# w_out's first piece split around the wait for the group norm: attention rows ahead of it, RWKV rows behind it

**Profile.** One profiled execution on the slowest core, in us unless ns is written; L12 is line 12 of the kernel. 1 busy time (PEld: TensorE's weight loads), 2 busy tenths in 40 slices (PEclk: granted clock), 3 DMA queues, 4 the chain that ended last, 5 costly groups with the idle time before them and its releaser, 6 DMA issues.

```text
span 1663.5 us, 20347 instructions
## 1 busy us (share of the span) xinstructions
PE 1535.4 (92%) x8398; PEld 790.2 (48%) x8399; DVE 356.5 (21%) x659; ACT 293.3 (18%) x456; POOL 34.5 (2%) x81
## 2 busy tenths in 40 slices
PE   5998798759999999999999999999999999999998
PEld 3885585643333333333333333333333686788543
DVE  2253550332121111111211112121111233300002
ACT  2223412021121211121111111111121233100000
POOL 5000020000000000000000000000000000000000
PEclk9999998867999999999999999999999999999999
DMA  9524702635999999999999999999999922444420
GB/s 354 189 87 177 253 3 102 269 145 209 428 428 428 428 429 429 428 428 429 429 429 428 429 429 429 429 429 429 429 429 428 378 101 102 149 153 151 154 101 26
DMA packets 75037, 503.22 MB, mean 303 GB/s; under 512 B 5278, under 2 KB 8496, under 8 KB 50416
## 3 DMA queue, kind: packets, MB, share of 16 engines
q1 hardware_dynamic: 72240, 498.22, 73.0%
q10 hardware_dynamic: 2752, 4.34, 0.7%
HBM read 501.49 MB, written 1.05 MB: 302 GB/s over the span
## 4 chain that ended last, share of the span: by engine, by line
PE 68%; DMA 25%; DVE 4%; ACT 2%; issue 1%; SPq 0%; ACTq 0%; DVEq 0%
DMA ring<-in_w_gate_up 23%; PE psum L1001 16%; PE psum L1037 9%; PE psum L1247 6%; PE psum L1262 5%; PE psum L587 5%; PE psum L1069 3%; PE psum L524 3%; PE psum L965 3%; PE psum L949 2%; PE psum L899 2%; PE psum L1204 2%; PE psum L1272 2%; DMA ring<-in_w_ada 1%; PE psum L994 1%; PE psum L1219 1%
## 5 line engine op out<-in xcount | busy, mean ns | idle before, releaser
L1001 PE MATMUL psum<-ring,work 128*64 128x512 f32 x2048 | 458.2, 598 | 43.8 <-DMA ring<-in_w_gate_up 43.8
L1001 PEld LDWEIGHTS psum<-ring,work 128*64 128x64 f32 x2048 | 140.7, 137 | 359.9 <-issue 270.4
L1037 PE MATMUL psum<-ring,work 128*64 128x512 f32 x1024 | 226.8, 595 | 1.6
L1972 DVE TENSOR_SCALAR work<-psum 128x512 f32<-128x512 f32 x32 | 22.1, 692 | 637.4 <-PE psum L1001 637.4
L1037 PEld LDWEIGHTS psum<-ring,work 128*64 128x64 f32 x1024 | 71.3, 137 | 136.6 <-issue 130.1
L1525 ACT ACTIVATE work<-work 128x512 f32<-128x512 f32 x32 | 20.1, 629 | 441.3 <-DVE work L1972 441.3
L1247 PE MATMUL psum<-xT,ring 128*128 128x256 f32 x448 | 96.9, 379 | 0.0
L1247 PEld LDWEIGHTS psum<-xT,ring 128*128 128x128 f32 x448 | 85.0, 190 | 11.5
L587 PE MATMUL psum<-hT,ring 128*128 128x256 f32 (+1 forms) x368 | 82.1, 385 | 2.8 <-ACT hT L1337 2.8
L1262 PE MATMUL psum<-ring 128*128 128x512 f32 x192 | 82.6, 592 | 0.0
L587 PEld LDWEIGHTS psum<-hT,ring 128*128 128x128 f32 (+1 forms) x368 | 69.5, 190 | 15.7 <-ACT hT L1337 3.2
(11 more groups left out here) (414 smaller groups left out, 1279.4 us busy)
## 6 DMA issues: line engine op xcount, KB each, us to landing
ring<-in_w_gate_up SPq DMA_DIRECT2D x128, 2048.0 KB, 32.0
ring<-in_w_down SPq DMA_DIRECT2D x72, 2048.0 KB, 35.3
ring<-in_w_ada SPq DMA_DIRECT2D x12, 2048.0 KB, 10.9
ring<-in_w_up SPq DMA_DIRECT2D x8, 2048.0 KB, 7.7
ring<-in_w_in SPq DMA_DIRECT2D x6, 2048.0 KB, 11.4
ring<-in_w_out SPq DMA_DIRECT2D x4, 2048.0 KB, 7.9
ring<-in_w_in_sb SPq DMA_DIRECT2D x4, 2048.0 KB, 22.6
ring<-in_w_mem_kv SPq DMA_DIRECT2D x1, 2048.0 KB, 8.9
```

Source lines behind the costliest of these rows:

```text
L1001: ins = mm(B(1 + u)[CAP * h:CAP * (h + 1), :], xe[:, k % 4, k // 4, :], w[:, k % 2, c0:c0 + 512], start=False, stop=k == KT - 1)
L1037: last = mm(B(3)[CAP * h:CAP * (h + 1), :], act[:, k % 4, k // 4, :], w[:, k % 4, 512 * h:512 * (h + 1)], start=k == 0, stop=k == KT - 1)
```

**Starting point.**

| what | value |
|---|---|
| median of 3 runs | 1663.67 us |
| the profiled execution | 1665.22 us |
| its span | 1663.5 us |
| TensorE matmul busy | 1535.4 us (92%) |
| VectorE busy | 356.5 us (21%) |
| ScalarE busy | 293.3 us (18%) |
| moved by DMA | 503.22 MB |
| w_out's matmuls (L899) busy, x128 | 30.4 us |
| mean granted TensorE clock | 0.974 |

**Reference program.**

```python
y_rwkv = rwkv7_time_mix(...)      # 512 features; ends with a group norm, + bonus, * g
y_moba = moba_attention(...)      # 512 features
x = x + gate1 * (concatenate([y_rwkv, y_moba], -1) @ w_out)     # w_out is 1024 x 1024
h = rms_norm(x, norm2_g) * (1 + scale2) + shift2
...
logits = h @ w_router + b_router  # 32 experts, the best 4 of each token
y = moe_ffn(h, ...)               # gate_up 1024 x 2048 and down 1024 x 1024 for every expert
return x + gate2 * y
```

**Change tried.** The first piece of `w_out` (n = 20) is multiplied with tiles 4 to 7 of `yT` ahead of the wait for `y_ready`, into the same two banks, and with tiles 0 to 3 behind it; the sums stay open in PSUM across the wait. The second piece (n = 21) stays behind the wait and behind the wait for `ada_summed`, with the tiles in the new order. The number of matmuls is the same. The first matmul into a bank carries the start flag for both of the bank's column groups.

```diff
+            def w_out_half(n, half, ks):
+
+                for jj in range(2):
+                    j = 2 * half + jj
+                    for k in ks:
+                        last = mm(bank2(4 + 2 * (n - 20) + half)[:, jj, :], slot8(pro_slot(n))[:, k, j * P:(j + 1) * P],
+                                  yT[:, k, :], start=k == 4 and jj == 0, stop=k == 3, skip_group_check=True)
+                return last
+
+            arrived(20)
+            for half in range(2):
+                w_out_half(20, half, range(4, KT))
             pe.wait_ge(*at("y_ready"))
-            for n in (20, 21):
-                arrived(n)
-                if n == 21:
-                    pe.wait_ge(S("ada_summed"), 12)
-                w = slot8(pro_slot(n))
-                for half in range(2):
-                    b = 4 + 2 * (n - 20) + half
-                    for jj in range(2):
-                        j = 2 * half + jj
-                        for k in range(KT):
-                            last = mm(bank2(b)[:, jj, :], w[:, k, j * P:(j + 1) * P], yT[:, k, :],
-                                      start=k == 0, stop=k == KT - 1)
-                    last.then_inc(S("halves_used"), 1)
+            for half in range(2):
+                w_out_half(20, half, range(4)).then_inc(S("halves_used"), 1)
+            arrived(21)
+            pe.wait_ge(S("ada_summed"), 12)
+            for half in range(2):
+                w_out_half(21, half, range(4, KT))
+                w_out_half(21, half, range(4)).then_inc(S("halves_used"), 1)
```

**Outcome.** The edit hardly moved the run time (-0.37%).

The changed kernel takes 1657.94 us, the median of 18 runs (1655.2 to 1663.68), against 1665.15 us for the kernel before in 18 runs of the same sessions (1660.94 to 1669.33). The ratio is 0.9963 with a 95% interval of 0.9952 to 0.9974: faster by 4 to 8 us.

The account below looks back on a forecast made before the run. It took a chain of single waits to bound the kernel around w_out, and DMA the expert loop. Moved work of 6.9 us plus 2.9 us of clock made a 9.8 us gain, giving 1654.0 us, range 1651.5 to 1657.0.

Parts of the forecast that it names:

- The moved work: TensorE's 9.47 us idle before w_out: a quarter of w_out's matmuls fits there, gains 6.88 us and leaves 2.6 us idle.
- The clock through the short wait: Remaining idle time before w_out: the clock holds its upper level through 2.6 us, gaining back 2.9 us.
- A smaller term: w_out behind the group norm wait: three halves' worth remain, 3 x 6.88 = 20.6 us, ending near 325.9 instead of 335.6 us.
- What reaches the end: Expert loop: its DMA-bound stream waits for TensorE to free the first slot, so an earlier start reaches the end whole.
- The shift of a few tenths to two microseconds: Router's stretch behind w_out, where the clock is low: time may shift by a few tenths to two microseconds.
- The second case: Short gap before the rest of w_out: if the clock falls there after all, about 7 us of gain remain; no chance given.

**Why the prediction was wrong in its size and right in its direction.**

All stretches below run from the moment TensorE's wait for the group norm ends; from the traces:

| kernel | w_out behind the wait, us | to the loop's first streamed matmul, us |
|---|---|---|
| before | 30.41 | 82.99 |
| changed (two traces) | 22.72 and 22.71 | 75.30 and 75.30 |
| changed, idle rest filled with unused matmuls | 21.03 | 73.95 |
| before, idle time filled with unused matmuls | 27.94 | 82.20 |
| new order alone, nothing ahead of the wait | 29.74 | 82.33 |

**The main cause.** The change is faster because a quarter of w_out's matmuls now runs while TensorE would wait for VectorE. With the idle time filled by unused matmuls the clock stays at its upper level over w_out, with the moved part and without it, and the two kernels differ there by 27.94 - 21.03 = 6.91 us; with the part put back behind the wait and the new order kept, the kernel took 1664.06 us (ratio 0.9993, 0.9978 to 1.0007), no gain. The other 0.78 us of the 7.69 us that w_out lost are clock.

**The moved work: right.** The forecast took 6.88 us for it, from the spacing of VectorE's additions, one for each quarter of w_out, and said that it fits into the 9.47 us of idle time and leaves 2.6 us. It was 6.91 us, and 2.56 us were left.

**The clock through the short wait: this step failed.** The forecast argued that the clock, which had held its upper level for some 4.4 us of the idle time before, would hold through 2.6 us, and booked the whole clock loss, 2.9 us by its reckoning, as gained back. The granted clock did hold while TensorE was idle, but it fell 0.4 to 0.5 us after the matmuls had begun again and stayed at the half level (1.2 of 2.4 GHz) for about 3.4 us, in both traces of the change. With the idle rest filled by unused matmuls it never fell, and w_out behind the wait took 21.03 us and not 22.72: the short wait cost 1.69 us. So of the 2.47 us of clock loss that the kernel before had (30.41 - 27.94), the change took back 0.78 us. Half of the time at the half level, 5.0 us before and 3.4 us now, gives the same losses: 2.5 and 1.7 us. How long the clock had held in one trace was no allowance: in the kernel with the new order alone, after the same idle time, it fell about 3 us in, where it had held 4.3 us before. The Trainium skill ("TensorE: Matmul & The Clock Gate", Part 1) says that the rate follows how busy the engine has been recently, and that the point at which the clock rises differs from run to run. The first agrees with these traces, as filling the idle time took the fall away; on the second, the kernel before and the one with the new order alone, one trace each with the same idle time, came back to the upper level 5.0 and 3.8 us after the wait.

**A smaller term.** The three quarters of w_out that stay behind the wait were priced at 3 x 6.88 = 20.6 us. At the upper level they took 21.03 us, mostly since the first result after a wait comes 0.47 us later than the one behind it: with the idle rest filled, 308.73 - 304.89 = 3.84 us to the first addition and 312.10 - 308.73 = 3.37 us to the second. The clock's loss of 2.9 us in the kernel before held the same 0.4 us; the clock alone was 2.47 us. Together: 9.8 forecast, less 1.7 for the clock and 0.4 for the first result, is the 7.7 us measured.

**What reaches the end: right.** The forecast said that the expert loop, though bound by its weight stream, would start and end earlier by the whole gain, since its loads wait for the first slots to come free. The shift of a few tenths to two microseconds that it allowed for the router's stretch did not come: from w_out's last addition to the loop's first streamed matmul it is 52.58 us before and in the changed kernel. From the loop's first streamed matmul to the end it is 1275.3 us before and 1275.2 us after, and 1274.9 to 1275.2 us in the four other traces.

**The time and its range.** The second case that the forecast named, about 7 us if the clock falls after all, came close and was held the less likely one. It counted no gain from the clock, where 0.78 us came, and the 7.2 us between the medians is known no better than to within 4 to 8 us. The median came out 3.9 us above the predicted 1654.0 us: some 2.5 us are the smaller gain (7.2 us between the medians, 9.7 forecast), and 1.5 us come from the kernel before itself, whose median is 1665.15 us over 18 runs where its first three runs gave 1663.67. The upper end, 1657.0 us, left 3.0 us above the forecast, room for either of these alone and not for both.

**What to carry to other kernels.**

Count work moved into an engine's idle time as gain, but do not count the clock that a shorter idle time seems to save: here 2.6 us of idleness still brought the clock down, after the work had begun again. A clock loss avoided at one wait can return at the next: with the quarter moved, filling the idle rest with unused matmuls saved 1.69 us in w_out and cost 1.69 us in the sum behind the next wait. Where runs of a kernel spread over 8 us, a median of three is uncertain by a microsecond or two, and a forecast in absolute time has to carry that in its range. A stage is known far better than the whole: in the six traces the wait for the group norm ended anywhere from 301.66 to 307.00 us, in stages that none of the edits touches, while the time from the loop's first streamed matmul to the end was 1274.9 to 1275.3 us in all of them.

**What was not expected of the hardware.**

The granted clock fell while TensorE was already busy again, 3.0 and 3.1 us after the last matmul ahead of the wait and 0.4 and 0.5 us after the first one behind it in the two traces: a clock that holds through an idle time does not show that the idle time was free. A wait of 3.28 us behind w_out cost nothing in four traces (the sum of squares took 3.72 us) and 1.69 us in the two where TensorE had been kept busy ahead of w_out (5.41 us): in these six traces the cost of the same wait went with what ran well ahead of it; why is not shown. Accumulating both column groups of a bank in one open group across the wait had no visible price: the first piece's second half came 3.38 us after its first one in the changed kernel, about half of the 6.9 us between whole halves.
